# The last layer's down projection with tokens in rows, and the final norm started during it

## Chip, cores and metric

One core of a Trainium2 chip runs the whole program in one launch. The metric is the device time of one execution in microseconds, by the median of several runs. Five engines work beside each other and meet by semaphores: TensorE (PE, with its weight loads as PEld), VectorE (DVE), ScalarE (ACT), GpSimd (POOL), and SyncE (SP), which here issues the DMAs of weights and output.

## What is computed

A mixer block (`first_block`) over 256 tokens of width 1024, and behind it two transformer layers, each with three kinds of attention and an MLP, and a last RMS norm. All is float32. The part that matters here is the MLP of a layer and the final norm:

```
def _rmsnorm(x, g):
    xf = x.astype(jnp.float32)
    y = xf * lax.rsqrt(jnp.mean(xf * xf, axis=-1, keepdims=True) + NORM_EPS)
    return (y * g.astype(jnp.float32)).astype(x.dtype)
...
    h2 = _rmsnorm(x, g_mlp)
    x = x + jnp.square(jax.nn.relu(h2 @ w_up)) @ w_down
    return x
...
    return _rmsnorm(x, g_final)
```

`w_up` is 1024 x 4096 and `w_down` 4096 x 1024. The output has one row of 1024 numbers for each token.

## The kernel before

The residual lives in SBUF as `xr`, features in partitions: 8 tiles of 128 features, each 256 tokens wide. Weights come through a ring of three slots (`ring`), one chunk of 2 MB at a time; SP issues a chunk when the slot's last product has been read (L711). A layer's MLP has eight up chunks (512 hidden features each) and eight down chunks: two halves `h` of 512 output features, each over four quarters `q` of the hidden features.

From the third up chunk on, a chunk is multiplied by the seven-product scheme (Strassen's, in Winograd's form): weights and tokens are cut into quarters, `weight_sums` on VectorE makes sums of weight quarters in `wsum` (L2792 to 2797), `token_sums` those of tokens (L2768 to 2773), and `seven` on TensorE makes the products in the order 1, 6, 5, 7, 2, 3, 4 (L1383). In a product the weights are the operand that stands in the array (128 x 128) and 128 tokens stream past: two halves of output features by four tiles of depth, eight matmuls of 128 columns, into one PSUM bank with features in partitions. For the down projection the four quarters `q` add up in the same seven banks. Each float32 matmul is two records in the trace.

PSUM has eight banks, given out in the order of `plan_layer`, a list of (name, engine that empties it, banks). `take_bank` makes TensorE wait until the earlier user of the bank has been emptied. `dn0_1` is product 1 of half 0, and so on.

VectorE puts the products together. `hidden` does so for the up chunks (L2722 to 2732), and ScalarE squares the result (L1774, L1776). `added(h)` does so for the down projection and adds onto `xr` (L2741 to 2758); its last two steps wait for product 3 (L2754) and product 4 (L2758). ScalarE copies product 1 out of its bank first (L1957, `first_product`). VectorE runs `added(0)` between two `weight_sums`, and `added(1)` after everything else.

Then comes the final norm. TensorE waits until every bank is empty and transposes `xr` into four banks `fin{m}{n}` (m: 128 tokens, n: 512 features), four 128 x 128 transposes each (L1428). ScalarE squares each bank and adds up along the row (L2073, with a read of the accumulator), VectorE adds the two halves (L2893), ScalarE takes the root (L2077), VectorE the reciprocal (L2896), and scales both banks by it and by the gain into `fin` (L2899). This happens for m = 0 and then for m = 1. SP writes each 128 x 512 tile out when it is ready (L753), 256 KB each. The gain `g_final` was loaded earlier, behind the last weights (L742).

Of the kernel before, what the change touches and what calls it, by code (L numbers as in the profile page):

```python
# [339 lines left out]
def plan_layer():  # L340
# [20 lines left out]
    p += [(f"{g}_{m}", "A" if m == 1 else "D", 1) for g in [f"up{c}" for c in range(FIRST_SEVEN, 8)] + ["dn0", "dn1"] for m in PRODUCTS]  # L361
# [19 lines left out]
PLAN_END = [(f"fin{m}{n}", "D") for m in range(2) for n in range(2)]  # L381
# [7 lines left out]
def build(nc, a, out, first=True, second=True, dump=None):  # L389
# [3 lines left out]
    with ctx:  # L393
# [152 lines left out]
        ssq, rstdf = take(4, (2, 2)), take(2)  # L546
# [48 lines left out]
        fin = arena[:, base + KT * T:base + KT * T + 2 * D].rearrange("p (m n) -> p m n", m=2)  # L595
# [9 lines left out]
        ly = LayerPool(sem, "layer", [((g, l), e, n) for l in range(LAYERS) for g, e, n in plan_layer()], 0, NB)  # L605
        en = Banks(sem, "end", PLAN_END)

# [7 lines left out]
        def bank(b, g, l=None):  # L615
            return psum[:, b.bank(g) if l is None else b.bank(g, l), :]
# [59 lines left out]
        def _(sp):  # L676
# [527 lines left out]
        def layer_tensor(pe, l, take_bank, turn):  # L1204
# [164 lines left out]
            def seven(i, w, x, sums, bank_of, first, last):  # L1369
# [6 lines left out]
                for m in PRODUCTS:  # L1376
# [4 lines left out]
                    for n in range(2):  # L1381
                        for k in range(half):
                            mm = pe.matmul(b[:, n * P:(n + 1) * P], left[:, k, n * P:(n + 1) * P], right[:, k, :],  # L1383
                                           start=first and n == 0 and k == 0, stop=last and k == half - 1, skip_group_check=True)
# [10 lines left out]
            for c in range(FIRST_SEVEN, 8):  # L1395
# [3 lines left out]
                seven(c - FIRST_SEVEN, w, ht, [tok[:, n] for n in range(4)], lambda m: take_bank(ly, f"up{c}_{m}", l), True, True)  # L1399
            for h in range(2):  # L1400
                for q in range(4):
                    w = use_chunk(pe, n0 + N_IN + 13 + 4 * h + q, l)
                    if h == 0:
# [3 lines left out]
                               lambda m: bank(ly, f"dn{h}_{m}", l) if q else take_bank(ly, f"dn{h}_{m}", l), q == 0, q == 3)  # L1407
# [4 lines left out]
        def _(pe):  # L1412
# [231 lines left out]
            if second:  # L1644
# [3 lines left out]
                for m in range(2):  # L1648
                    for n in range(2):
                        b = take_bank(en, f"fin{m}{n}")  # L1650
                        for k in range(4):
                            mm = turn(b[:, k * P:(k + 1) * P], xr[:, 4 * n + k, m * P:(m + 1) * P])
                        mm.then_inc(en.filled, 1)


        def norm_scalar(act, b, g, squares, l, done, emptied, wait):
# [298 lines left out]
        def _(act):  # L1955
# [110 lines left out]
            if second:  # L2066
                for l in range(LAYERS):
                    layer_scalar(act, l, copy, done, emptied)
                act.activation(rsq[:, 0:1], one_, ACT.Sqrt)
                for m in range(2):  # L2070
                    for n in range(2):
                        en.wait_filled(act, f"fin{m}{n}")
                        act.activation(sq[:, 4 * m + 2 * n:4 * m + 2 * n + 2, :].rearrange("p a t -> p (a t)"),  # L2073
                                       bank(en, f"fin{m}{n}"), ACT.Square, accum_out=ssq[:, m, n:n + 1])
                    done("final_squares")
                    act.wait_ge(sem("final_sums"), m + 1)
                    act.activation(rstdf[:, m:m + 1], ssq[:, m, 0:1], ACT.Sqrt, bias=eps(NORM_EPS), scale=1.0 / D)  # L2077
                    done("final_roots")

# [427 lines left out]
        def layer_vector(dve, l, done, emptied, bc, fence):  # L2507
# [227 lines left out]
            def added(h):  # L2735

                x11, x12 = [xr[:, 4 * h:4 * h + 2, r] for r in (slice(0, P), slice(P, T))]
                x21, x22 = [xr[:, 4 * h + 2:4 * h + 4, r] for r in (slice(0, P), slice(P, T))]
                g = f"dn{h}"
                ly.wait_emptied(dve, f"{g}_1", l)  # L2740
                dve.tensor_tensor(x11, v1, x11, ALU.add)  # L2741
                emptied_all(dve.tensor_tensor(v2, product(g, 6), v1, ALU.add), 1)
                fence()
                p5 = product(g, 5)
                dve.tensor_tensor(v4, p5, v2, ALU.add)
                dve.tensor_tensor(x22, p5, x22, ALU.add)
                emptied_all(dve.tensor_tensor(v3, product(g, 7), v2, ALU.add), 2)
                fence()
                dve.tensor_tensor(x12, x12, v4, ALU.add)
                dve.tensor_tensor(x22, x22, v3, ALU.add)  # L2750
                dve.tensor_tensor(x21, x21, v3, ALU.add)
                emptied_all(dve.tensor_tensor(x11, product(g, 2), x11, ALU.add), 1)
                fence()
                emptied_all(dve.tensor_tensor(x12, product(g, 3), x12, ALU.add), 1)  # L2754
# [172 lines left out]
```

## Time and profile before

| what | value |
|---|---|
| median of 3 runs | 1595.86 us (1595.25 to 1596.62) |
| profiled execution | 1595.55 us |
| its span, first to last instruction | 1593.5 us |
| granted TensorE clock, mean | 0.985 |
| TensorE busy | 1528.8 us, 96% |
| weight loads busy | 1344.9 us, 84% |
| VectorE busy | 801.8 us, 50% |
| ScalarE busy | 336.4 us, 21% |
| GpSimd busy | 274.6 us, 17% |

The busy shares are means over stages with different limits. The chain of work that ended last gives the order in which things bound each other; a table by stage gives busy time and clock of one stretch. The granted clock is a share of full speed (1.00 is 2.4 GHz). The span ends when SP has seen the last write land.

### The profile page before, as it was taken

How to read it: one execution, taken by the hardware profiler on the slowest of the kernel's cores; microseconds unless marked ns; L12 is line 12 of the kernel's file. 1: busy time of each engine (PE TensorE's matmuls, PEld its weight loads, DVE VectorE, ACT ScalarE, POOL GpSimd, SP SyncE). 2: the span in 40 equal slices, each digit the busy share in tenths (PEclk: the TensorE clock that was granted, in tenths of full speed). 3: DMA queues.
4: the chain of work that ended last, by engine and by line, in shares of the span. 5: the costliest groups of instructions: out<-in, count | busy, mean ns of one | idle time of the engine just before them, and what ended most of it. 6: DMA issues, size and time to landing. Idle time of an engine off the chain costs nothing.

```text
span 1593.5 us, 32163 instructions
## 1 busy us (share of the span) xinstructions
PE 1528.8 (96%) x14083; PEld 1344.9 (84%) x14083; DVE 801.8 (50%) x1492; ACT 336.4 (21%) x712; POOL 274.6 (17%) x145
## 2 busy tenths in 40 slices
PE   7999999799799899999999999999999999999998
PEld 2667768688689688998888999998999888899997
DVE  2342334655653326667531866522766753176643
ACT  1102133533432301033400121000104340012000
POOL 3404001000000035762200000003566310000000
PEclk9999999899899999999999999999999999999999
DMA  9322330000002524433334444553443323344551
GB/s 350 113 69 90 107 132 3 2 3 16 5 15 95 134 106 159 159 109 131 132 110 155 159 159 165 183 158 107 159 159 132 134 107 130 134 159 167 182 183 39
DMA packets 110907, 191.68 MB, mean 120 GB/s; under 512 B 20888, under 2 KB 27296, under 8 KB 110640
## 3 DMA queue, kind: packets, MB, share of 16 engines
q1 hardware_dynamic: 109776, 188.29, 34.4%
q8 instruction: 111, 1.82, 0.5%
q0 software_dynamic: 960, 1.33, 0.3%
q14 instruction: 28, 0.23, 0.0%
q10 hardware_dynamic: 32, 0.01, 0.0%
HBM read 188.57 MB, written 1.05 MB: 119 GB/s over the span
## 4 chain that ended last, share of the span: by engine, by line
PE 85%; DVE 4%; PEld 3%; ACT 2%; issue 2%; DMA 2%; DVEq 1%; ACTq 1%; SPq 0%; PEldq 0%
PE psum L1383 22%; PE psum L1242 13%; PE psum L1217 13%; PE psum L939 6%; PE psum L864 4%; PE psum L1493 3%; PE psum L1238 3%; PEld psum L1512 2%; PE psum L1428 2%; PE psum L1100 2%; PE psum L1512 2%; PE psum L1532 1%; DMA arena<-in_x 1%; PE psum L1462 1%; PE psum L1307 1%
## 5 line engine op out<-in xcount | busy, mean ns | idle before, releaser
L1383 PEld LDWEIGHTS psum<-arena 128*128 128x128 f32 x3136 | 350.5, 192 | 0.1
L1383 PE MATMUL psum<-arena 128*128 128x128 f32 x3136 | 350.5, 274 | 0.0
L1242 PEld LDWEIGHTS psum<-arena 128*128 128x128 f32 x2240 | 254.3, 192 | 8.7 <-issue 8.0
L1242 PE MATMUL psum<-arena 128*128 128x128 f32 x2240 | 260.9, 275 | 0.0
L1957 ACT ACTIVATE arena<-psum 128x512 f32<-128x512 f32 (+6 forms) x238 | 116.1, 494 | 646.4 <-PE psum L1383 176.7
L1217 PE MATMUL psum<-arena 128*128 128x256 f32 x928 | 202.6, 379 | 0.0
L1217 PEld LDWEIGHTS psum<-arena 128*128 128x128 f32 x928 | 175.3, 189 | 25.6 <-issue 0.3
L817 POOL TENSOR_TENSOR arena<-arena 128x1024 f32<-128x1024 f32 x12 | 28.2, 2353 | 565.3 <-DMA arena<-in_w_in 516.1
L939 PEld LDWEIGHTS psum<-arena 64*64 64x64 f32 x3072 | 92.3, 134 | 6.6 <-issue 4.4
L939 PE MATMUL psum<-arena 64*64 64x64 f32 x3072 | 96.1, 219 | 1.4 <-issue 1.4
L1512 PE MATMUL psum<-arena 128*128 128x256 f32 x336 | 73.4, 379 | 0.8 <-issue 0.8
L1512 PEld LDWEIGHTS psum<-arena 128*128 128x128 f32 x336 | 63.2, 189 | 11.8 <-issue 2.8
L2792 DVE TENSOR_TENSOR arena<-arena 128x1024 f32<-128x1024 f32 x28 | 34.3, 1225 | 63.7 <-PE psum L1383 60.6
L864 PE MATMUL psum<-arena 128*128 128x256 f32 x256 | 58.9, 387 | 3.6 <-DVE arena L2254 3.5
L864 PEld LDWEIGHTS psum<-arena 128*128 128x128 f32 x256 | 48.7, 193 | 12.5 <-issue 3.8
L1428 PE MATMUL psum<-arena 128*128 128x128 f32 (+2 forms) x331 | 47.6, 283 | 11.4 <-DMA arena<-in_c_ctx 4.7
L1493 PE MATMUL psum<-arena 128*128 128x256 f32 (+1 forms) x176 | 56.6, 479 | 0.4 <-issue 0.3
L1428 PEld LDWEIGHTS psum<-arena 128*128 128x128 f32 (+2 forms) x331 | 38.4, 148 | 19.7 <-issue 12.4
L1493 PEld LDWEIGHTS psum<-arena 128*128 128x128 f32 x176 | 33.3, 191 | 23.2 <-issue 20.6
L1238 PE MATMUL psum<-arena 128*128 128x256 f32 x224 | 49.3, 380 | 0.0
L1238 PEld LDWEIGHTS psum<-arena 128*128 128x128 f32 x224 | 42.1, 189 | 6.4 <-issue 0.7
L2349 DVE COPY_PREDICATED arena<-arena,psum 128x256 f32<-128x256 int32 x60 | 27.7, 500 | 28.0 <-PE psum L939 27.3
(392 smaller groups left out, 1914.2 us busy)
## 6 DMA issues: line engine op xcount, KB each, us to landing
arena<-in_w_in SPq DMA_DIRECT2D x33, 2048.0 KB, 7.8
arena<-in_w_up SPq DMA_DIRECT2D x16, 2048.0 KB, 8.6
arena<-in_w_down SPq DMA_DIRECT2D x16, 2048.0 KB, 7.9
arena<-in_w_out SPq DMA_DIRECT2D x6, 2048.0 KB, 8.3
arena<-in_w_branch SPq DMA_DIRECT2D x6, 2048.0 KB, 7.6
arena<-in_mod_w SPq DMA_DIRECT2D x5, 2048.0 KB, 14.1
arena<-in_w_in SPq DMA_DIRECT2D x3, 1024.0 KB, 6.0
arena<-in_w_in SPq DMA_DIRECT2D x12, 256.0 KB, 4.7
```

The source lines that it names most:

```text
L864: mm = pe.matmul(b[:, i * T:(i + 1) * T], w[:, k, c0 + i * P:c0 + (i + 1) * P], raw[:, k, :], start=k == 0 and i == 0, stop=k == KT - 1, s ...
L939: mm = pe.matmul(b[r, u * HALF:(u + 1) * HALF], left(u, r), right[r, u, :], start=True, stop=True)
L1100: pe.matmul(b[:, t * T:(t + 1) * T], w[:, k, c:c + P], mix[:, k, :], start=k == 0 and t == 0, stop=False, skip_group_check=True)
L1217: mm = pe.matmul(b[:, i * T:(i + 1) * T], w[:, k, c:c + P], src[:, k, :], start=k == 0, stop=k == ks - 1)
L1238: mm = pe.matmul(b[:, 0:T], right[:, k, :], left[:, k, :], start=k == 0, stop=k == half - 1)
L1242: mm = pe.matmul(b[:, n * P:(n + 1) * P], left[:, k, n * P:(n + 1) * P], right[:, k, :], start=k == 0, stop=k == half - 1)
L1383: mm = pe.matmul(b[:, n * P:(n + 1) * P], left[:, k, n * P:(n + 1) * P], right[:, k, :], start=first and n == 0 and k == 0, stop=last and ...
L1428: return pe.transpose(dst, src, ident[0:n, 0:n])
L1493: mm = pe.matmul(b[:, n0:512], w[:, k, c0:c0 + P], xt[:, k, n0:512], start=k == 0, stop=k == KT - 1)
L1512: mm = pe.matmul(b[:, n * T:(n + 1) * T], left[:, k, n * P:(n + 1) * P], right[:, k, :], start=k == 0, stop=k == half - 1)
L1957: return act.activation(dst, src, ACT.Copy, scale=scale)
L2792: dve.tensor_tensor(s1, w21, w22, ALU.add)
```

## The change

In the last layer alone, the down projection is turned round: in `seven`, with `tokens_in_rows`, the token tiles stand in the array and 256 weight columns stream past, four matmuls of 256 columns for a product, and the result has tokens in partitions. For that the residual is transposed ahead of the down projection: TensorE makes 16 transposes into four new banks `row{m}{n}`, and ScalarE copies them back over the memory of `xr`, now seen as `rows` (2 x 1024, tokens in partitions). `added` works on slices of `rows`.

The final norm needs no transposes then. ScalarE squares the first 512 features after `added(0)`, and VectorE multiplies them by the gain there and then. Of the second half, ScalarE squares three quarters after product 3 has been added, and the last quarter after product 4. The root and the reciprocal are made once for both token tiles. ScalarE scales the two tiles of the first half, and VectorE those of the second half with the gain. SP writes the two tiles of the first half, then the two of the second.

```
+    if l == LAYERS - 1:
+        p += [(f"row{m}{n}", "A", 1) for m in range(2) for n in range(2)]
...
-        fin = arena[:, base + KT * T:base + KT * T + 2 * D].rearrange("p (m n) -> p m n", m=2)
+        rows = xr.rearrange("p k t -> p (k t)").rearrange("p (m n) -> p m n", m=2)
...
-                for m in range(2):
-                    for n in range(2):
-                        en.wait_emptied(sp, f"fin{m}{n}")
-                        sp.dma_start(out[0, m * P:(m + 1) * P, n * 512:(n + 1) * 512], fin[:, m, n * 512:(n + 1) * 512]).then_inc(s_out, 16)
+                for n, ready in enumerate(("first_half_scaled", "second_half_scaled")):
+                    for m in range(2):
+                        sp.wait_ge(sem(ready), m + 1)
+                        sp.dma_start(out[0, m * P:(m + 1) * P, n * 512:(n + 1) * 512], rows[:, m, n * 512:(n + 1) * 512]).then_inc(s_out, 16)
...
-                    for n in range(2):
+                    for n in range(1 if tokens_in_rows else 2):
                         for k in range(half):
...
+                            if tokens_in_rows:
+                                mm = pe.matmul(b[:, 0:T], right[:, k, :], left[:, k, :], start=first and k == 0, stop=last and k == half - 1,
+                                               skip_group_check=True)
...
+            if l == LAYERS - 1:
+                for m in range(2):
+                    for n in range(2):
+                        b = take_bank(ly, f"row{m}{n}", l)
+                        for k in range(4):
+                            mm = turn(b[:, k * P:(k + 1) * P], xr[:, 4 * n + k, m * P:(m + 1) * P])
+                        mm.then_inc(ly.filled, 1)
...
+        def final_squares(act, slot, x, total):
+            n = x.shape[1]
+            act.activation(sq[:, slot:slot + n // T, :].rearrange("p a t -> p (a t)"), x, ACT.Square, accum_out=total)
...
+            if l == LAYERS - 1:
+                ly.wait_filled(act, "row11", l)
+                for m in range(2):
+                    for n in range(2):
+                        emptied(ly, copy(rows[:, m, 512 * n:512 * n + 512], bank(ly, f"row{m}{n}", l)))
+                done("rows_ready")
             first_product("dn0")
             act.wait_ge(sem("mlp_added"), 4 * l + 2)
+            if l == LAYERS - 1:
+                act.activation(rsq[:, 0:1], one_, ACT.Sqrt)
+                for m in range(2):
+                    final_squares(act, 2 * m, rows[:, m, 0:512], ssq[:, 0, m:m + 1])
+                done("final_squares")
             first_product("dn1")
...
+                act.wait_ge(sem("mlp_added"), 4 * LAYERS - 1)
+                final_squares(act, 4, rows[:, 1, 512:1024], ssq[:, 1, 1:2])
+                final_squares(act, 6, rows[:, 0, 512:768], ssq[:, 1, 0:1])
+                act.wait_ge(sem("mlp_added"), 4 * LAYERS)
+                final_squares(act, 7, rows[:, 0, 768:1024], ssq[:, 2, 0:1])
+                done("final_squares")
+                act.wait_ge(sem("final_sums"), 1)
+                act.activation(rstdf, ssq[:, 0, :], ACT.Sqrt, bias=eps(NORM_EPS), scale=1.0 / D)
+                done("final_roots")
+                act.wait_ge(sem("first_half_gained"), 1)
+                act.wait_ge(sem("final_inverses"), 1)
                 for m in range(2):
...
+                    act.activation(rows[:, m, 0:512], rows[:, m, 0:512], ACT.Copy, scale=rstdf[:, m:m + 1]).then_inc(sem("first_half_scaled"), 1)
...
+            if l == LAYERS - 1:
+                dve.wait_ge(sem("final_gain_landed"), 16)
+                dve.wait_ge(sem("final_squares"), 1)
+                for m in range(2):
+                    dve.tensor_tensor(rows[:, m, 0:512], rows[:, m, 0:512], gfb[:, 0:512], ALU.mult)
+                done("first_half_gained")
             added(1)
...
+                dve.wait_ge(sem("final_squares"), 2)
+                dve.tensor_tensor(ssq[:, 0, :], ssq[:, 0, :], ssq[:, 1, :], ALU.add)
+                fence()
+                dve.tensor_tensor(ssq[:, 0, 0:1], ssq[:, 0, 0:1], ssq[:, 2, 0:1], ALU.add)
+                done("final_sums")
+                dve.wait_ge(sem("final_roots"), 1)
+                dve.reciprocal(rstdf, rstdf)
+                done("final_inverses")
                 for m in range(2):
...
+                    dve.scalar_tensor_tensor(rows[:, m, 512:1024], rows[:, m, 512:1024], rstdf[:, m:m + 1], gfb[:, 512:1024],
+                                             ALU.mult, ALU.mult).then_inc(sem("second_half_scaled"), 1)
```

## Rows read from the trace of the kernel before

**Rows 1.** Chain of waits, from 1408 us on: start us, us, what.

```profile
1408.89 175.10 PE psum L1383 x1568
...
1584.02 0.43 DVE arena L2758
...
1584.59 0.64 PE psum L1428 x4
...
1586.64 0.16 DVE arena L2893
...
1586.87 0.29 ACT arena L2077
...
1587.22 0.16 DVE arena L2896
...
1587.47 1.41 DVE arena L2899 x2
```

**Rows 2.** Table by stage: stretch, length; per engine busy (instructions); clock, DMA.

```profile
1483.95:1584.00 100.05, 100.03 (x896) 99.84 (x895) 45.09 (x54) 2.21 (x6) 0.00 (x0) 1.00 0.37 132
...
667.65:679.86 12.21, 12.21 (x59) 10.43 (x57) 11.02 (x26) 0.38 (x1) 9.07 (x4) 1.00 0.49 173
```

**Rows 3.** Timeline of TensorE: start us, us, engine, line [idle before].

```profile
693.90 0.82 PE L1428 MATMUL psum<-arena 128*128 128x128 f32 x6
694.55 1.95 PE L1242 MATMUL psum<-arena 128*128 128x128 f32 x16
...
1584.59 1.94 PE L1428 MATMUL psum<-arena 128*128 128x128 f32 x16 [0.61 <-DVE arena L2758]
```

**Rows 4.** Timeline of VectorE and ScalarE, 1480 to 1524 us.

```profile
1480.20 0.43 DVE L2722 TENSOR_TENSOR arena<-psum,arena 128x256 f32<-128x256 f32 x1 [0.19 <-issue]
1480.71 0.42 DVE L2725 TENSOR_TENSOR arena<-psum,arena 128x256 f32<-128x256 f32 x1
...
1481.54 0.42 DVE L2728 TENSOR_TENSOR arena<-psum,arena 128x256 f32<-128x256 f32 x1
...
1485.17 0.63 ACT L1776 ACTIVATE arena<-arena 128x512 f32<-128x512 f32 x1
...
1523.27 0.38 ACT L1957 ACTIVATE arena<-psum 128x256 f32<-128x256 f32 x1 [37.48 <-PE psum L1383]
```

**Rows 5.** Timeline from 1573 us on, and the output writes' durations in ns.

```profile
1573.78 0.42 DVE L2741 TENSOR_TENSOR arena<-arena 128x256 f32<-128x256 f32 x1 [11.30 <-ACT arena L1957]
...
1585.84 0.59 ACT L2073 ACTIVATE arena<-psum 128x512 f32<-128x512 f32 x1
...
1588.25 3.12 SPq L753 DMA_DIRECT2D out<-arena  x4
...
L753 SPq DMA_DIRECT2D out<-arena x4: 332/338/361, 1588.2 to 1591.0; - x4
```

**Rows 6.** Groups by line: shapes xcount | busy us, mean ns | idle before.

```profile
L1664 ACT ACTIVATE arena<-arena 128x256 f32<-128x256 f32 x24 | 8.6, 409 | 141.1 <-DVE arena L2702 132.4 <-DVEq L2835 8.7
...
L2899 DVE SCALAR_TENSOR_TENSOR arena<-psum,arena 128x512 f32<-128x512 f32 x4 | 2.8, 746 | 0.2
```

**Rows 7.** DMA rate, 1588 to 1594 us, 40 slices of 0.15 us.

```profile
GB/s 0 0 0 0 0 0 0 164 396 382 410 369 355 396 410 382 232 0 0 0 0 164 396 382 410 341 396 382 410 382 232 0 0 0 0 0 0 0 0 0
```

**Rows 8.** The gain's load: issue on SP; KB and us to landing.

```profile
1546.91 0.58 SPq L742 DMA_DIRECT2D arena<-in_g_final  x1
...
arena<-in_g_final SPq DMA_DIRECT2D x1, 512.0 KB, 8.6
```

**Rows 9.** Table by stage, for stretches with transposes; columns as in rows 2.

```profile
49.18:52.24 3.06, 3.06 (x16) 3.06 (x17) 1.88 (x4) 2.38 (x6) 0.00 (x0) 0.58 1.01 400
52.24:56.00 3.76, 3.76 (x17) 3.24 (x17) 1.00 (x2) 1.70 (x2) 2.35 (x1) 0.89 0.64 228
...
690.22:704.24 14.02, 14.02 (x129) 13.26 (x128) 10.20 (x18) 5.66 (x20) 6.80 (x3) 1.00 0.43 151
...
1584.60:1586.60 2.00, 1.93 (x16) 1.69 (x16) 0.00 (x0) 1.27 (x4) 0.00 (x0) 1.00 0.00 0
```

More of the change, by code:

```diff
@@ L360, in plan_layer @@
     p += [(f"up{n}", "A", 1) for n in range(2, 2 * FIRST_SEVEN)]
-    p += [(f"{g}_{m}", "A" if m == 1 else "D", 1) for g in [f"up{c}" for c in range(FIRST_SEVEN, 8)] + ["dn0", "dn1"] for m in PRODUCTS]
+    p += [(f"up{c}_{m}", "A" if m == 1 else "D", 1) for c in range(FIRST_SEVEN, 8) for m in PRODUCTS]
+    if l == LAYERS - 1:
+        p += [(f"row{m}{n}", "A", 1) for m in range(2) for n in range(2)]
+    p += [(f"dn{h}_{m}", "A" if m == 1 else "D", 1) for h in range(2) for m in PRODUCTS]
     return p
@@ L545, in build @@
         nmx, sums, rsum = [take(8, (2, 2, 2)) for _ in range(3)]
-        ssq, rstdf = take(4, (2, 2)), take(2)
+        ssq, rstdf = take(6, (3, 2)), take(2)
         top8 = take(16, (2, 8))
@@ L604, in build @@
         rd = Banks(sem, "read", PLAN_READ)
-        ly = LayerPool(sem, "layer", [((g, l), e, n) for l in range(LAYERS) for g, e, n in plan_layer()], 0, NB)
-        en = Banks(sem, "end", PLAN_END)
+        ly = LayerPool(sem, "layer", [((g, l), e, n) for l in range(LAYERS) for g, e, n in plan_layer(l)], 0, NB)
         s_slot = [sem(f"slot{s}_landed") for s in range(SLOTS)]
@@ L1368, in layer_tensor, with seven @@
             raw_tiles(pe, pieces, range(KT - 2, KT), "raw2_ready", l)
-            def seven(i, w, x, sums, bank_of, first, last):
+            def seven(i, w, x, sums, bank_of, first, last, tokens_in_rows=False):
                 s1, s2, s4 = [wsum[:, i % 2, n] for n in range(3)]
@@ L1380, in seven @@
                     b = bank_of(m)
-                    for n in range(2):
+                    for n in range(1 if tokens_in_rows else 2):
                         for k in range(half):
-                            mm = pe.matmul(b[:, n * P:(n + 1) * P], left[:, k, n * P:(n + 1) * P], right[:, k, :],
-                                           start=first and n == 0 and k == 0, stop=last and k == half - 1, skip_group_check=True)
+                            if tokens_in_rows:
+                                mm = pe.matmul(b[:, 0:T], right[:, k, :], left[:, k, :], start=first and k == 0, stop=last and k == half - 1,
+                                               skip_group_check=True)
+                            else:
+                                mm = pe.matmul(b[:, n * P:(n + 1) * P], left[:, k, n * P:(n + 1) * P], right[:, k, :],
+                                               start=first and n == 0 and k == 0, stop=last and k == half - 1, skip_group_check=True)
                             if m == 4 and n == 0 and k == 0:
@@ L1406, in layer_tensor @@
                     mm = seven(8 - FIRST_SEVEN + 4 * h + q, w, x, (hid1[:, q], hid2[:, q], token_halves(x)[1], hid4[:, q]),
-                               lambda m: bank(ly, f"dn{h}_{m}", l) if q else take_bank(ly, f"dn{h}_{m}", l), q == 0, q == 3)
+                               lambda m: bank(ly, f"dn{h}_{m}", l) if q else take_bank(ly, f"dn{h}_{m}", l), q == 0, q == 3, l == LAYERS - 1)
                     if q < 3:
@@ L1647, in _ @@
                 ly.wait_all(pe)
[L1648 to L1653, printed above, removed]
         def norm_scalar(act, b, g, squares, l, done, emptied, wait):
@@ L2735, in added @@
             def added(h):
-                x11, x12 = [xr[:, 4 * h:4 * h + 2, r] for r in (slice(0, P), slice(P, T))]
-                x21, x22 = [xr[:, 4 * h + 2:4 * h + 4, r] for r in (slice(0, P), slice(P, T))]
+                if l == LAYERS - 1:
+                    shaped = lambda v: v.rearrange("p a t -> p (a t)")
+                    x11, x21 = [rows[:, 0, 512 * h + o:512 * h + o + T] for o in (0, T)]
+                    x12, x22 = [rows[:, 1, 512 * h + o:512 * h + o + T] for o in (0, T)]
+                    if h == 0:
+                        dve.wait_ge(sem("rows_ready"), 1)
+                else:
+                    shaped = lambda v: v
+                    x11, x12 = [xr[:, 4 * h:4 * h + 2, r] for r in (slice(0, P), slice(P, T))]
+                    x21, x22 = [xr[:, 4 * h + 2:4 * h + 4, r] for r in (slice(0, P), slice(P, T))]
@@ L2739, in added @@
+                w1, w2, w3, w4 = [shaped(v) for v in (v1, v2, v3, v4)]
+                half_sum = lambda g, m: shaped(product(g, m))
                 g = f"dn{h}"
                 ly.wait_emptied(dve, f"{g}_1", l)
-                dve.tensor_tensor(x11, v1, x11, ALU.add)
-                emptied_all(dve.tensor_tensor(v2, product(g, 6), v1, ALU.add), 1)
+                dve.tensor_tensor(x11, w1, x11, ALU.add)
+                emptied_all(dve.tensor_tensor(w2, half_sum(g, 6), w1, ALU.add), 1)
                 fence()
-                p5 = product(g, 5)
@@ L2757, in added @@
                     gained(dve, next_gain, "raw1_ready", (4 * h, 4 * h + 1))
-                emptied_all(dve.tensor_tensor(x21, x21, product(g, 4), ALU.subtract), 1)
+                emptied_all(dve.tensor_tensor(x21, x21, half_sum(g, 4), ALU.subtract), 1)
                 done("mlp_added")
```

38 lines of the change are left out of this document (10 added, 28 removed).

## Prediction

> **What bounds the kernel now.** I read the chain of waits first, from its end. It shows one long piece of TensorE, the products of halves at L1383 without a break for 175.10 us (1568 matmuls), and then, from 1584.02 us, a handover between engines: VectorE's last residual sum, TensorE's transposes, ScalarE's squares, VectorE's sum of squares, ScalarE's root, VectorE's reciprocal and scaling, and all that again for the second half of the tokens [rows 1]. So two stretches of the last layer matter: the down projection, where TensorE is the bound, and the tail behind it, where nothing is busy for long. The table by stage gives the first: 100.05 us at granted clock 1.00, TensorE busy 100.03 of it [rows 2]. The tail runs from 1584.02 to the span's end at 1593.5, 9.48 us. The profiled execution took 1595.55 us, 2.05 more than its span, and the runs' median is 1595.86, 0.31 above it. The sum below is made on the profiled execution and then moved by 0.31.
>
> **Part 1, the products turned round.** 56 products (2 halves, 4 chunks, 7 products) are made of 8 matmuls of 128 columns before, and of 4 of 256 after; each is two records in the trace (896 = 56 x 8 x 2). Before, a product takes 100.05 / 56 = 1.787 us. The turned form is in the trace already: the seven products of the va chunk, tokens in rows, take 12.21 us [rows 2], 1.744 us each, at the same clock. 56 x 0.042 = **2.37 us less**. The ends are zero (the pace stays at 1.787) and 2.4. I take 2.37, since the nearest row has the same operand shapes, and the weights of the array are loaded half as often. The waits for weight sums don't decide: VectorE, which makes them, then idles 11.30 us in the last chunks [rows 5].
>
> **Part 2, the residual's transposes in front of it.** Sixteen 128x128 transposes go between the last up chunk and the down projection, in TensorE's unbroken piece, so all of their time is on the path. In the attention six of them between products take from 693.90 to 694.55, 0.108 us each, so 1.73 us for sixteen. At the end of the kernel before, sixteen took 1.94 with the last one's way through the array [rows 3]. I take **1.85 us more**, with 1.73 to 1.95 as ends.
>
> Around it two waits are added. TensorE's transposes wait for PSUM banks, the third and fourth for those of up7's products 6 and 5; VectorE takes product 6 from 1480.20, and the two sums that follow at once free 5 and 7 near 1482, ahead of 1483.95 when up7 ends [rows 4]. Behind them wait dn0's products, of which the fifth to seventh need the banks of the transposes. ScalarE frees these behind the squares of up7, which end at 1485.80 [rows 4]: by four copies of at most 0.63 us, from the end of the transposes, that is at 1488.4 for the last. dn0's fifth product starts at 1483.95 + 1.85 + 4 x 1.744 = 1492.8. Spare: 4.4 us; without it TensorE waits one for one. ScalarE has nothing else then: it idles 37.48 us up to 1523.27 [rows 4].
>
> **Part 3, what moves beside the down projection, cost nothing.** The residual sums of half 0 keep their number and shape. First-half squares, and the gains multiplied in, stand on ScalarE after dn0 and on VectorE after its last weight sums, before 1573.78; two squares and two products of 512 columns, at most 0.75 us each [rows 4, 6], fit into the 11.30 us there [rows 5]. The gain vector must have landed: issued 1546.91, 8.6 us to landing, so 1555.5 [rows 8]. If that cover went, added(1) would start late, but has 10 us to spare. ScalarE's squares of three quarters of the second half (0.63 + 0.41 and the accumulator's read) follow product 3's sum, one product (1.744) ahead of the end: 1.05 + 0.3 us, done as product 4 arrives [rows 4, 6]. SP waits only for the output by then.
>
> **Part 4, the tail.** Counted from the start of the last residual sum, L2758. Before: 0.43 for it, transposes, squares, two rounds of root and scaling; the first write is issued at 4.23 (1588.25), the last at 7.0 (1591.0), and the span ends 2.5 after that [rows 1, 5].
> After: sum ends 0.43. Handover to ScalarE 0.07 (VectorE's end at 1586.80 to ScalarE's start at 1586.87 [rows 1]), square of 256 columns 0.41 [rows 6]: 0.91. Accumulator read and handover to VectorE 0.21 (square ends 1585.84 + 0.59, sum starts 1586.64 [rows 1, 5]): 1.12. First small sum 0.16, drain 0.08 to 0.10 (as between 1480.20 + 0.43 and 1480.71 [rows 4]), second 0.16: 1.54. Handover and root 0.07 + 0.29: 1.90; handover and reciprocal 0.06 + 0.16: 2.12 [rows 1]. Then both engines scale: ScalarE two tiles of 0.63 from 2.19, ends 2.82 and 3.45; VectorE two of 0.75 [rows 6], overlapping as the pair of 1.41 does [rows 1], from 2.21, ends 2.96 and 3.62.
> So scaling ends 3.62 instead of 7.0. But the writes don't follow it. SP issues at 2.85, 3.48, 3.82 and 4.16 (0.34 each [rows 5]). The DMA row, in slices of 0.15 us, shows that before, each pair of writes moves 0.52 MB in 1.35 us at near 390 GB/s. The data starts within the first slice that shows any, by its rate at 1589.14, 0.89 us after the issue; that of the second pair ends by the same reckoning at 1592.59, 0.91 before the span's end [rows 7]. Four writes issued 1.3 us apart in all take 4 x 0.675 = 2.70 us in a row: data from 3.74 to 6.44, span end 7.35. That is **2.13 us less** than 9.48. If writes in flight together went faster than pairs did, the floor is the last issue plus 2.47, 6.63: 2.85 less. If each write paid a gap of 0.1 us, 1.8 less.
>
> **Sum.** -2.37 + 1.85 - 2.13 = **-2.65 us**: profiled execution 1592.9, median 1593.2. The ends give -2.37 + 1.73 - 2.85 = -3.5 and, with the pace unchanged and gaps between writes, 0 + 1.95 - 1.8 = +0.15.
>
> A rule is weighed here against the row. Before, the transposes at the end run right behind the products, 16 in 1.94 us [rows 3], at granted clock 1.00 [rows 9]. The Trainium skill (TensorE: Matmul & The Clock Gate, Part 4: PE-mode transpose) has it that the high clock does not engage for transposes. By that rule part 2 would cost more than 1.85, and what follows could too, as in rival C; the row does not agree with it.
>
> **The rivals.**
> A. *The writes overlap.* The four writes are bounded by their issue, not by bytes: -2.37 + 1.73 - 2.85 = -3.5, so 1592.4; with a somewhat quicker handover -4. For it: issues stand only 0.34 apart. Against it: within a pair the rate stays at 341 to 410 GB/s, most slices above 380 [rows 7], so the pairs look bound by bytes.
> B. *The pace is not gained.* The down products stay at 1.787, as TensorE's L1383 stream has no gaps to give back, or the transposes' gain is spent on them: +1.85 - 2.13 = -0.3, so 1595.6. For it: the va stretch is only 12.21 us long. Against it: it shows 1.744 at the same clock.
> C. *The clock falls at the transposes.* Slower side. At 49.18 us sixteen transposes run at granted clock 0.58 and take 3.06 us, and the products behind them at 0.89 for 3.76 us more [rows 9]. There TensorE came from a stretch of small work and waits; here it comes from 75 us of products without a break (1408.89 to 1483.95). Price: 3.06 - 1.85 = 1.2 us for the transposes, and half of every microsecond of products at 1.2 GHz. It decides from 2.9 us of such products on, where 1.2 + 1.45 eats the 2.65; with 6 us of them the time is -2.65 + 1.2 + 3.0 = +1.55, 1597.4, and past +0.2% from 9.3 us on. Against it: the attention, with six transposes every 10 us, shows clock 1.00, and so do the sixteen at the end of the kernel before [rows 9].
> D. *The tail isn't shortened.* The change might put the new squares on the path instead of beside it (if product 3's sum came late). Then the tail grows by 1.3 us and the total is -1.35, 1594.5; this lies inside the range.
>
> **How the numbers follow.** 0.2% of 1595.86 is 3.2 us, about what a measurement of this kernel can tell from no change. Forecast 0.55 (of which 0.08 lies past -3.2, by terms that each come out 0.2 better), A 0.18, B 0.13, D 0.06, C 0.08. Faster by over 0.2%: 0.08 + 0.18 + 0.02 for a shorter handover = 0.28. Slower: 0.05, the part of C with a long fall of the clock, and 0.02 for a wait that I don't see, 0.07. Within 0.2%: 0.65. The forecast's own range is 1592.3 to 1594.2. The range for 8 in 10 takes in A, D and B: 1591.5 to 1595.7.
>
> **What would show it.** In the trace after: the stretch of 56 products at 97.7 us (part 1; B if 100); sixteen transposes ahead of it within 1.95 us with no idle time and granted clock 1.00 (part 2; C if lower); TensorE's last matmul near 1583.4; from the last residual sum to the first write 2.85 us, and four writes as one block of data of 2.7 us (A if shorter); no idle time on TensorE for a bank in dn0. The forecast is wrong if the tail takes more than 8 us or the products' pace is above 1.77.

## The result, and the profile after

The changed kernel takes 1587.98 us (median of 4 runs, 1585.51 to 1590.43) against 1596.0 of the kernel before: ratio 0.9949, 95% interval 0.9934 to 0.9965. Forecast were 1593.2 us and 2.65 us less; it is 8.0 less, below the range of 1591.5 to 1595.7. The profiled execution of the changed kernel spans 1588.6 us, 4.9 less than before's 1593.5.

The chain of waits of the changed kernel, from the last layer's up products on (start us, us, what; ACTq is time at ScalarE's sequencer):

```profile
1407.54 75.04 PE psum L1388 x672
1482.58 1.75 PE psum L1440 x16
1484.33 96.87 PE psum L1385 x448
...
1581.22 0.42 DVE arena L2790
...
1581.72 0.42 ACT arena L1676
1582.14 0.12 ACTq L1980
...
1582.76 0.30 ACT arena L2096
...
1583.11 0.17 DVE arena L2934
```

It answers to [rows 1]. The 16 transposes (L1440) take 1.75 us, with no gap on either side. The 56 products turned round (L1385) take 96.87 us against 100.05 in [rows 2]. From the last residual sum (L2790) there is one round of root and reciprocal, and the span ends 7.4 us later, against 9.48. The table by stage (columns as in rows 2) gives the clock:

```profile
1482.58:1484.33 1.75, 1.75 (x18) 1.75 (x16) 1.51 (x2) 1.25 (x3) 0.00 (x0) 1.00 0.38 26
1484.33:1581.20 96.87, 96.85 (x448) 84.58 (x447) 44.76 (x55) 5.42 (x16) 0.00 (x0) 1.00 0.37 135
1581.20:1588.60 7.40, 0.00 (x0) 0.00 (x0) 2.32 (x6) 2.14 (x5) 0.00 (x0) 0.76 0.37 142
```

The clock is 1.00 through transposes and products. The writes on SP (with the shortest, median and longest duration in ns, and the first and last start), and the DMA rate from 1580 to 1589 us in slices of 0.225 us, which answer to [rows 5, 7]:

```profile
1584.14 1.96 SPq L754 DMA_DIRECT2D out<-arena  x4
...
L754 SPq DMA_DIRECT2D out<-arena x4: 343/409/461, 1584.1 to 1585.6; - x4
...
GB/s 0 0 0 0 0 0 0 0 0 0 0 0 0 0 0 0 0 0 0 0 0 0 255 382 410 355 382 419 328 419 364 383 401 364 201 0 0 0 0 0
```

The first write is issued 2.92 us after L2790 starts, the last 4.4 us after it, and the four make one block of data of some 2.7 us.

From the start of L1388 to the span's end the changed kernel needs 181.06 us, the kernel before 184.61 (1408.89 to 1593.5): 3.55 us less. But the up products start at 1407.54 instead of 1408.89, so 1.35 us come from ahead of anything that was meant to change. They lie in the second layer's attention. The timeline of the kernel before there (POOL is GpSimd, summing weight quarters for the gates; L2647 is VectorE scaling a pair of heads' attention weights, four instructions; L1351 is TensorE's product with the values):

```profile
1271.38 2.00 POOL L846 TENSOR_TENSOR arena<-arena 128x1024 f32<-128x1024 f32 x1 [9.39 <-DVEq L2835]
...
1273.61 2.36 POOL L834 TENSOR_TENSOR arena<-arena 128x1024 f32<-128x1024 f32 x1 [0.24 <-issue]
...
1276.12 2.00 POOL L838 TENSOR_TENSOR arena<-arena 128x1024 f32<-128x1024 f32 x1
...
1276.25 4.77 DVE L2647 TENSOR_SCALAR arena<-arena 128x128 f32<-128x128 f32 x4
...
1278.30 2.38 POOL L840 TENSOR_TENSOR arena<-arena 128x1024 f32<-128x1024 f32 x1 [0.18 <-issue]
...
1287.09 0.88 PE L1351 MATMUL psum<-arena 128*64 128x256 f32 x8 [1.21 <-ACT arena L1957]
```

And of the changed kernel, the same instructions (lines moved by the diff):

```profile
1271.31 2.36 POOL L847 TENSOR_TENSOR arena<-arena 128x1024 f32<-128x1024 f32 x1 [9.39 <-DVEq L2873]
...
1273.91 2.36 POOL L835 TENSOR_TENSOR arena<-arena 128x1024 f32<-128x1024 f32 x1 [0.24 <-issue]
...
1276.18 2.76 DVE L2669 TENSOR_SCALAR arena<-arena 128x128 f32<-128x128 f32 x4
...
1276.42 2.16 POOL L839 TENSOR_TENSOR arena<-arena 128x1024 f32<-128x1024 f32 x1
...
1284.26 2.36 DVE L2669 TENSOR_SCALAR arena<-arena 128x128 f32<-128x128 f32 x4
...
1285.74 0.87 PE L1352 MATMUL psum<-arena 128*64 128x256 f32 x8
```

Alone, such a group of four takes 1.01 us (shown under x10_before_later_sums). Before, VectorE comes to it at 1276.25, 0.13 after GpSimd began a sum, and is done at 1281.02, behind two sums. After, GpSimd's sum of 2.00 us takes 2.36, the following ones start later, VectorE comes before the next one has begun, and its group takes 2.76. Its next group meets a sum, and TensorE's wait of 1.21 us for ScalarE at L1351 is gone. So this stage became faster with a GpSimd instruction that became slower. The new order doesn't always win, though. In the first layer of the same execution VectorE comes 0.23 us ahead of the sum, too, and there its group takes 4.93 us:

```profile
760.66 4.93 DVE L2669 TENSOR_SCALAR arena<-arena 128x128 f32<-128x128 f32 x4
...
760.89 2.00 POOL L839 TENSOR_TENSOR arena<-arena 128x1024 f32<-128x1024 f32 x1
```

What tips it there, no run here shows. The code of these instructions is not in the diff. What is in the diff is a line that the prediction did not price:

```
-        ssq, rstdf = take(4, (2, 2)), take(2)
+        ssq, rstdf = take(6, (3, 2)), take(2)
```

Every tile allocated behind `ssq` stands 8 bytes further. The last is `spare_sum`, from which GpSimd's last gate sum (L846) reads for the last two gate chunks of each layer. The four executions of L846 that read it take 2.00 us before and 2.36 after; the other eight take 2.36 in both.

### The profile page after: what moved, and what is told of

The parts are those of the page before. It is cut to its first block, busy times and chain, and to the rows that moved or that the text cites. A ratio compares the mean times of both kernels' runs of the same rounds, so it can differ in the third digit from the quotient of the medians.

```text
span 1588.6 us, 31275 instructions
## 1 busy us (share of the span) xinstructions
PE 1524.6 (96%) x13635; PEld 1328.9 (84%) x13635; DVE 800.8 (50%) x1491; ACT 339.8 (21%) x719; POOL 276.2 (17%) x145
## 4 chain that ended last, share of the span: by engine, by line
PE 85%; DVE 4%; PEld 3%; ACT 2%; issue 2%; DMA 2%; DVEq 1%; ACTq 1%; SPq 0%; PEldq 0%
PE psum L1388 16%; PE psum L1243 14%; PE psum L1218 13%; PE psum L1385 6%; PE psum L940 6%; PE psum L865 3%; PE psum L1505 3%; PE psum L1239 3%; PEld psum L1524 2%; PE psum L1440 2%; PE psum L1101 2%; PE psum L1524 2%; PE psum L1544 1%; PE psum L1308 1%; DMA arena<-in_x 1%
## 5 line engine op out<-in xcount | busy, mean ns | idle before, releaser
L1243 PEld LDWEIGHTS psum<-arena 128*128 128x128 f32 x2240 | 254.3, 192 | 8.7 <-issue 8.0
L1243 PE MATMUL psum<-arena 128*128 128x128 f32 x2240 | 260.9, 275 | 0.0
L1388 PEld LDWEIGHTS psum<-arena 128*128 128x128 f32 x2240 | 250.4, 192 | 0.1
L1388 PE MATMUL psum<-arena 128*128 128x128 f32 x2240 | 250.5, 274 | 0.0
L1218 PE MATMUL psum<-arena 128*128 128x256 f32 x928 | 202.6, 379 | 0.0
L1218 PEld LDWEIGHTS psum<-arena 128*128 128x128 f32 x928 | 175.3, 189 | 25.6 <-issue 0.3
L1385 PE MATMUL psum<-arena 128*128 128x256 f32 x448 | 97.0, 379 | 0.0
L1385 PEld LDWEIGHTS psum<-arena 128*128 128x128 f32 x448 | 84.8, 190 | 11.9
L1524 PE MATMUL psum<-arena 128*128 128x256 f32 x336 | 73.4, 379 | 0.8 <-issue 0.8
L1524 PEld LDWEIGHTS psum<-arena 128*128 128x128 f32 x336 | 63.2, 189 | 11.8 <-issue 2.8
L865 PE MATMUL psum<-arena 128*128 128x256 f32 x256 | 58.9, 388 | 3.6 <-DVE arena L2276 3.5
L865 PEld LDWEIGHTS psum<-arena 128*128 128x128 f32 x256 | 48.6, 192 | 12.7 <-issue 3.8
L1440 PE MATMUL psum<-arena 128*128 128x128 f32 (+2 forms) x331 | 47.8, 284 | 11.0 <-DMA arena<-in_c_ctx 4.9
L1440 PEld LDWEIGHTS psum<-arena 128*128 128x128 f32 (+2 forms) x331 | 38.9, 149 | 19.2 <-issue 11.9
L1505 PEld LDWEIGHTS psum<-arena 128*128 128x128 f32 x176 | 32.9, 189 | 23.1 <-issue 20.6
L1239 PE MATMUL psum<-arena 128*128 128x256 f32 x224 | 49.3, 380 | 0.0
```

The costliest lines, as they stand in the source:

```text
L865: mm = pe.matmul(b[:, i * T:(i + 1) * T], w[:, k, c0 + i * P:c0 + (i + 1) * P], raw[:, k, :], start=k == 0 and i == 0, stop=k == KT - 1, s ...
L1218: mm = pe.matmul(b[:, i * T:(i + 1) * T], w[:, k, c:c + P], src[:, k, :], start=k == 0, stop=k == ks - 1)
L1239: mm = pe.matmul(b[:, 0:T], right[:, k, :], left[:, k, :], start=k == 0, stop=k == half - 1)
L1385: mm = pe.matmul(b[:, 0:T], right[:, k, :], left[:, k, :], start=first and k == 0, stop=last and k == half - 1, skip_group_check=True)
L1440: return pe.transpose(dst, src, ident[0:n, 0:n])
L1505: mm = pe.matmul(b[:, n0:512], w[:, k, c0:c0 + P], xt[:, k, n0:512], start=k == 0, stop=k == KT - 1)
```

## Experiments

Times are medians; ratios are to the kernel before on the same chip, with their 95% interval. "Steps" are the distances between the starts of TensorE's scores (L1307 of before) of one pair of heads and the next in the timeline; the one from the tenth pair to the eleventh is 9.15 us in both layers of the kernel before. In the first profiled execution of the changed kernel it is 9.31 in the first layer and 7.88 in the second.

**x1_after_again.** The changed kernel, unaltered.

> The changed kernel once more, unaltered. The trace pair so far: the changed part, from the start of the last layer's up products to the span's end, is 181.06 us against 184.61, 3.55 us shorter; 1.35 us more come from ahead of it, in the second layer's attention. Theory 1 (addresses): six columns for ssq instead of four move every later tile by 8 bytes, among them the buffer from which GpSimd's last gate sum reads; that sum takes 2.36 us instead of 2.00, and VectorE's scalings (L2647 of before) meet GpSimd's sums at another moment. Then the median is 1586 to 1590 again, at least 2 us below the 1592.4 that the changed part alone gives. Theory 2 (chance): who comes first of VectorE and GpSimd differs from run to run in any kernel. Then the median lies anywhere from 1586 to 1593, and the kernel before has such a spread too.

1589.35 us (6 runs, 1586.63 to 1591.03), ratio 0.9961 (0.9949 to 0.9973). This time the step is 7.87 in both layers, and the sums take 2.37 us: the span is 1584.8. From the seven-product part of the first layer to the attention of the second there are 1.7 us less, too; that is taken up with x8_mixed. The changed kernel's runs differ by up to 5 us. Of the 3.8 us between the two traced executions 1.4 are the first layer's step and 1.7 this stretch; the other 0.7 lie ahead of the first layer's attention.

**x2_old_addresses.** The change with the old addresses.

```
-        ssq, rstdf = take(6, (3, 2)), take(2)
+        ssq, rstdf = take(4, (2, 2)), take(2)
-                final_squares(act, 7, rows[:, 0, 768:1024], ssq[:, 2, 0:1])
+                final_squares(act, 7, rows[:, 0, 768:1024], nmx[:, 0, 0, 0:1])
-                dve.tensor_tensor(ssq[:, 0, 0:1], ssq[:, 0, 0:1], ssq[:, 2, 0:1], ALU.add)
+                dve.tensor_tensor(ssq[:, 0, 0:1], ssq[:, 0, 0:1], nmx[:, 0, 0, 0:1], ALU.add)
```

> The changed kernel, with ssq at its old four columns and the third pair of sums in a tile that is not in use any more (nmx), so that every other tile has its old address. Theory 1 (addresses): GpSimd's last gate sum takes 2.00 us again, the attention runs as in the kernel before, and the time is that of before less 3.55: 1592.4, within 0.8. Theory 2 (chance): as the run of the changed kernel beside it. Theory 3 (code): the change of instructions itself, fewer of them on TensorE, moves the attention: 1586 to 1590 as the changed kernel.

1591.77 us (12 runs), ratio 0.9980 (0.9972 to 0.9989): 3.3 us less than before, close to the 3.55 of the changed part in the trace. Its timeline in the second layer shows the attention of the kernel before:

```profile
1271.12 2.00 POOL L847 TENSOR_TENSOR arena<-arena 128x1024 f32<-128x1024 f32 x1 [9.39 <-DVEq L2873]
...
1275.99 4.78 DVE L2669 TENSOR_SCALAR arena<-arena 128x128 f32<-128x128 f32 x4
...
1286.84 0.88 PE L1352 MATMUL psum<-arena 128*64 128x256 f32 x8 [1.23 <-ACT arena L1977]
```

**x3_before_moved.** The kernel before with that one line of `ssq` and nothing else.

```
-        ssq, rstdf = take(4, (2, 2)), take(2)
+        ssq, rstdf = take(6, (3, 2)), take(2)
```

> The kernel before with ssq of six columns and nothing else changed: later tiles move by 8 bytes. Theory 1 (addresses): GpSimd's last gate sum takes 2.36 us, the attention runs as in the changed kernel, and the time is 1588.0 + 3.55 = 1591.5, from 1589 to 1594.7 by the spread of the changed kernel's runs. Theories 2 and 3: 1596, as the kernel before.

1591.66 us (9 runs), ratio 0.9981 (0.9972 to 0.9991): 3.4 us less without any of the change. Its timeline:

```profile
1268.13 2.37 POOL L846 TENSOR_TENSOR arena<-arena 128x1024 f32<-128x1024 f32 x1 [9.39 <-DVEq L2835]
...
1273.00 2.75 DVE L2647 TENSOR_SCALAR arena<-arena 128x128 f32<-128x128 f32 x4
...
1273.25 2.16 POOL L838 TENSOR_TENSOR arena<-arena 128x1024 f32<-128x1024 f32 x1
...
1282.56 0.88 PE L1351 MATMUL psum<-arena 128*64 128x256 f32 x8
```

The two gains add up: 0.9980 x 0.9981 = 0.9961, the ratio of x1_after_again beside them.

**x4_before_moved_64.** The kernel before, moved by 64 bytes.

```
         ssq, rstdf = take(4, (2, 2)), take(2)
+        take(16)
```

> The kernel before with 16 unused columns behind ssq: later tiles move by 64 bytes instead of 8. Theory 1 with the step of an address deciding (its place within a line of 64 bytes): GpSimd's last gate sum takes 2.00 us and the time is 1596.0 as before. Theory 1 with any move deciding: another time, 1590 to 1595. Theories 2 and 3: 1596.

1595.18 us (11 runs), ratio 1.0001 (0.9992 to 1.0010). The sum takes 2.00 us, the group 4.78:

```profile
1271.21 2.00 POOL L847 TENSOR_TENSOR arena<-arena 128x1024 f32<-128x1024 f32 x1 [9.39 <-DVEq L2836]
...
1276.08 4.78 DVE L2648 TENSOR_SCALAR arena<-arena 128x128 f32<-128x128 f32 x4
```

A move by 64 bytes does nothing that these runs can tell. Theories 2 (chance) and 3 (code) fall with x2 to x4 as what sets the two kernels apart; chance keeps a part in which way a layer of the changed kernel falls (9.31 or 7.87).

**x5_spare_moved and x6_spare_back.** Which tile it is: x2_old_addresses with `spare_sum` alone moved by 8 bytes, and the changed kernel with `spare_sum` alone put back on its old place within 64 bytes.

```
+        take(2)
         spare_sum = take(half * T)
```

and, from the changed kernel,

```
+        take(14)
         spare_sum = take(half * T)
```

> The changed kernel with every tile at its old address (as in x2_old_addresses, 1591.8 against 1595.1) but one: spare_sum, the last tile, stands 8 bytes further. GpSimd's last gate sum of the last two gate chunks reads it. Theory 1, narrowed to this tile: that sum takes 2.36 us in place of 2.00, VectorE's scaling groups (4.77 + 1.01 us) become 2.75 + 2.36, the attention steps of 9.16 us become 7.87, and the time falls from 1591.8 to that of the changed kernel, 1588 to 1590. Rival: another tile that moved (wi, top8, fc to fn) does it: 1591.8 stays.

> The changed kernel with 14 unused columns ahead of spare_sum: this tile stands 64 bytes behind its place in the kernel before, all others between ssq and it 8 bytes further, as in the changed kernel. Theory 1, narrowed to this tile: the sum takes 2.00 us, VectorE's scalings wait through two of GpSimd's sums (4.77 us), and the time is 1591.8. Rival, another tile: 1588 to 1590.

1585.90 us (5 runs), ratio 0.9952 (0.9940 to 0.9965), some 2 us below what was expected, and 1591.47 us (9 runs), ratio 0.9976 (0.9966 to 0.9986). In their timelines the sum takes 2.37 us and 2.00, and VectorE's group follows it. First x5, then x6:

```profile
1268.65 2.37 POOL L848 TENSOR_TENSOR arena<-arena 128x1024 f32<-128x1024 f32 x1 [9.39 <-DVEq L2874]
...
1273.53 2.76 DVE L2670 TENSOR_SCALAR arena<-arena 128x128 f32<-128x128 f32 x4
```

```profile
1269.30 2.00 POOL L848 TENSOR_TENSOR arena<-arena 128x1024 f32<-128x1024 f32 x1 [9.39 <-DVEq L2874]
...
1274.18 4.77 DVE L2670 TENSOR_SCALAR arena<-arena 128x128 f32<-128x128 f32 x4
```

It is this tile. The traces with it on its old place, or 64 bytes behind (before, x2, x4 and x6), show the step at 9.15 to 9.17 in all eight layers. Those with it 8 bytes further and the start of GpSimd's sums unaltered (the changed kernel, x1, x3, x5, x7, x8, x11 and x12) show 7.87 or 7.88 in 13 of 16 layers, and 9.30 to 9.32 in the first layer of the changed kernel, x8 and x11.

**x7_one_port.** VectorE's scaling with its elements in another order.

```
-                            dve.tensor_scalar(wgt[:, s, x, o:o + w], pp[:, s, x, o:o + w], rsum[:, s, x, m:m + 1], None, ALU.mult)
+                            dve.tensor_scalar(crossed(wgt[:, s, x, o:o + w]), crossed(pp[:, s, x, o:o + w]), rsum[:, s, x, m:m + 1], None, ALU.mult)
```

Here `crossed` is `v.rearrange("p (a b) -> p b a", a=2)`.

> The changed kernel, with the elements of VectorE's scaling of the attention weights taken in another order (two halves by turns), so that neither operand is read or written in steps of one element; the result is the same. If VectorE is held off by GpSimd in these instructions because they run two elements at a time and need what GpSimd's sums hold, they now take 0.3 to 0.5 us each whatever GpSimd does: a group of four about 1.3 us in place of 2.65, 3.4, 4.35, 2.75 or 4.9. The attention steps that are above 9.66 and 7.87 lose 0.5 to 2 us each, 3 to 4 us in a layer, and the time is 1580 to 1585, with a smaller spread. Rival: the waits come from something else (the fences, the engine's order): groups as before or 0.3 us longer, and the time 1588 to 1592.

1588.75 us (5 runs), ratio 0.9959 (0.9946 to 0.9973). The rival was right about the time and the groups: they take 1.16 us alone and 2.93 and 2.33 where they meet GpSimd, held as before:

```profile
1274.49 2.93 DVE L2672 TENSOR_SCALAR arena<-arena 128x128 f32<-128x128 f32 x4
```

That steps of one element are what makes VectorE wait is not borne out. The Trainium skill (SBUF — State Buffer, SBUF: two separate sides) says that VectorE, in certain forms, and GpSimd take turns at a shared pair of ports, which one instruction holds to its end. The groups of 4.77 us, which end right behind GpSimd's second sum, agree with such turns; which form needs the ports no run here shows.

**x10_before_later_sums.** The kernel before with the collision taken away in another manner: GpSimd starts the last chunk's sums one set of attention weights later.

```
                         if c == GATES - 1:
-                            gp.wait_ge(sem("weights_ready"), l * len(PAIRS) + 8)
+                            gp.wait_ge(sem("weights_ready"), l * len(PAIRS) + 9)
```

> The kernel before with that one number changed (GpSimd's last gate sums behind the ninth set of attention weights instead of the eighth), all addresses as they were, so GpSimd's sum stays at 2.00 us. If the gain of 3.4 us that 8 bytes gave (x3_before_moved) came by the collision of GpSimd and VectorE, it is had here without a moved address: the step of 9.15 us becomes 7.87 in both layers, 2.6 us, or 3.4 to 4.3 where the clock doesn't fall in the second layer: 1591 to 1593. Rival: the longer sum or the address itself does it in another way: 1595, as before.

1593.53 us (12 runs), ratio 0.9983 (0.9972 to 0.9993). The addresses and the sum of 2.00 us are those of the kernel before. VectorE's group now runs alone, and the step is 7.87 in both layers:

```profile
1272.92 2.00 POOL L846 TENSOR_TENSOR arena<-arena 128x1024 f32<-128x1024 f32 x1 [9.39 <-DVEq L2835]
...
1277.80 1.01 DVE L2647 TENSOR_SCALAR arena<-arena 128x128 f32<-128x128 f32 x4
...
1287.36 0.87 PE L1351 MATMUL psum<-arena 128*64 128x256 f32 x8
```

By medians this is 2.7 us less, where 2.6 were expected from the two steps, so it is the collision that costs, not the address itself. The traced execution (1595.89) shows the two steps' gain but has lost it elsewhere: its first layer's 4-column matmuls (L1225) start at 595.81 us against 591.27 in the kernel before, behind a granted clock of 0.91 from 300 to 500 us against 0.93.

**x8_mixed.** The changed kernel with two groups of matmuls of the projections taken by turns.

```
-            tokens("wi", w, 2 * P, 4)
-            b = take_bank(ly, "fl", l)
-            for k in range(KT):
-                mm = pe.matmul(b[0:FOX_ROWS, 0:T], w[:, k, 260:260 + FOX_ROWS], ht[:, k, :], start=k == 0, stop=k == KT - 1)
+            bw, b = take_bank(ly, "wi", l), take_bank(ly, "fl", l)
+            for j in range(2 * KT):
+                m, k = divmod(j, KT)
+                mm = pe.matmul(bw[:, m * 4:m * 4 + 4], ht[:, k, m * P:(m + 1) * P], w[:, k, 2 * P:2 * P + 4], start=k == 0, stop=k == KT - 1)
...
+                if j % 2:
+                    k = j // 2
+                    mm = pe.matmul(b[0:FOX_ROWS, 0:T], w[:, k, 260:260 + FOX_ROWS], ht[:, k, :], start=k == 0, stop=k == KT - 1)
```

> The changed kernel, with the 16 matmuls of 4 columns (wi) and the 8 of 256 columns (fl) taken by turns, two and one, instead of one group after the other. In the trace of the kernel before the fl group takes 5.35 us at granted clock 0.67 behind 3.5 us of 4-column matmuls, and in two of the runs 3.67 at 1.00 in the second layer. If the clock falls for the stretch of narrow matmuls, it stays at 1.00 now in both layers: 1.68 us less in each layer where it fell, 3.4 us less than the changed kernel beside it at most, 1.7 at least. Rival: the fall comes from something else, such as the place in time: no difference from the changed kernel (1588 to 1590).

1586.37 us (5 runs, 1585.03 to 1587.06), ratio 0.9945 (0.9933 to 0.9958). The table by stage of the kernel before, for the narrow matmuls and the group behind them in the second layer, then of x3_before_moved, then of x8_mixed:

```profile
1106.70:1110.20 3.50, 3.50 (x34) 3.50 (x32) 0.00 (x0) 0.38 (x1) 1.37 (x1) 1.00 0.05 19
1110.20:1115.40 5.20, 5.20 (x19) 3.18 (x19) 0.17 (x1) 0.00 (x0) 5.05 (x3) 0.67 0.00 0
```

```profile
1105.10:1108.60 3.50, 3.50 (x33) 3.47 (x32) 0.00 (x0) 0.38 (x1) 1.93 (x1) 1.00 0.03 12
1108.60:1112.20 3.60, 3.60 (x19) 2.45 (x19) 0.17 (x1) 0.00 (x0) 3.45 (x3) 1.00 0.00 0
```

```profile
591.40:597.66 6.26, 6.26 (x45) 5.45 (x46) 0.17 (x1) 0.18 (x1) 5.91 (x3) 1.00 0.00 0
1105.00:1111.24 6.24, 6.24 (x45) 5.43 (x45) 0.17 (x1) 0.16 (x1) 5.91 (x3) 1.00 0.00 0
```

Behind 3.5 us of 4-column matmuls the clock is 0.67 in the kernel before, a mean of time at 1.2 and time at 2.4 GHz, and 1.00 in x3, all of it at 2.4; the stretches are 1.6 us apart in length, for the same code. Mixed, both groups take 6.26 us at 1.00 in both layers, against 8.7 with the fall and 7.1 without. So part of the runs' spread is that fall. In the second layer it came in all six traces with a first-layer step of 9.15 or more (before, the changed kernel, x2, x4, x6 and x11) and stayed away in x1, x3, x5, x7 and x12, where that step is 7.87. But x10 has 7.87 and the fall, so the attention's step alone doesn't settle it. In the first layer it stayed away in x10 alone. The 1.7 to 3.4 us that were expected of mixing are not seen in the medians: by them, x8_mixed and the changed kernel can't be told apart (0.9945 against 0.9949, and 0.9961 when it was run again).

**x9_best.** The changed kernel with the edits of x8_mixed and x10_before_later_sums.

> The changed kernel with the narrow matmuls mixed (as in x8_mixed) and GpSimd's sums for the last gate chunk started one step later: behind the ninth set of attention weights instead of the eighth, so that VectorE's scaling of the ninth (4.9 or 2.75 us when it meets GpSimd's sums) runs alone, 1.0 us. TensorE needs these sums some 12 us later. If the collision is what decides, the attention step of 9.16 to 9.3 us is 7.87 in both layers in every run: 1584 to 1586, the spread below 2 us, and 0.6 to 1.3 less than x8_mixed. Rival: the sums now come late for TensorE, or collide with something else: 1587 or more.

1585.60 us (5 runs, 1582.73 to 1586.64), ratio 0.9941 (0.9928 to 0.9954): the lowest of all, its interval overlapping those of x8_mixed and the changed kernel. The step is 7.87 in both layers of the trace. The spread is 3.9 us, not below 2 as expected, and only one execution was traced: whether the collision or the fall comes back in the others, or something else makes them differ, is open.

**x11_late_squares and x12_two_writes.** The tail, one run each: three quarters of the second half's squares put back behind the last sum, and two writes instead of four.

```
-                act.wait_ge(sem("mlp_added"), 4 * LAYERS - 1)
+                act.wait_ge(sem("mlp_added"), 4 * LAYERS)
                 final_squares(act, 4, rows[:, 1, 512:1024], ssq[:, 1, 1:2])
                 final_squares(act, 6, rows[:, 0, 512:768], ssq[:, 1, 0:1])
-                act.wait_ge(sem("mlp_added"), 4 * LAYERS)
```

```
                         sp.wait_ge(sem(ready), m + 1)
+                        if m:
+                            continue
...
-                sp.wait_ge(s_out, 64)
+                sp.wait_ge(s_out, 32)
```

> The changed kernel with ScalarE's squares of the other three quarters of the second half behind the last residual sum, too, instead of one product ahead of it. By the prediction's tail they are hidden in the changed kernel and cost 0.63 + 0.41 us here and nothing else: from the last residual sum to the span's end 8.4 to 8.5 us in place of 7.4. Rival: the tail is bound by something beside the chain (the writes' bytes alone): 7.4 stays.

> The changed kernel with two of its four output writes, those of the first 128 tokens; the other half of the output is left unwritten. SP keeps all four waits. If the writes are bound by bytes, as the prediction has it, the data takes 1.35 us instead of 2.7 and the tail is 6.0 to 6.1 us in place of 7.4. If by their issue (0.34 each, rival A), it ends 2.47 us behind the last issue, some 6.7.

The chains of waits, from the last residual sum on, of x11 (span 1587.5) and of x12 (span 1584.6), and the latter's two writes on SP:

```profile
1579.06 0.42 DVE arena L2789
...
1579.57 0.63 ACT arena L1676
1580.20 0.92 ACTq L1980
```

```profile
1578.52 0.42 DVE arena L2792
...
1579.02 0.42 ACT arena L1678
1579.43 0.12 ACTq L1982
```

```profile
L756 SPq DMA_DIRECT2D out<-arena x2: 343/352/361, 1581.4 to 1582.0; - x2
```

ScalarE holds the chain for 0.63 + 0.92 us in the one and 0.42 + 0.12 in the other. To the span's end it is 1587.5 - 1579.06 = 8.4 us and 1584.6 - 1578.52 = 6.1 us. Both were expected within 0.1. The squares are worth 8.4 - 7.4, about 1.0 us. The writes' experiment decides less than was expected of it. Its last write is issued at 1582.0, 3.5 us behind the last residual sum and not 4.2, so rival A, with 2.47 behind the last issue, gives 6.0 as well. What tells them apart is the changed kernel itself: its last of four writes is issued 4.4 us behind that sum, so A gives 6.9. By bytes it is 2.92 + 0.89 + 2.70 + 0.91 = 7.4, and 7.4 was measured, with one block of data without a gap. So the writes are bound by bytes.

## Why the prediction was wrong, point by point

*The step that failed* is not one of its four parts but what the sum leaves out. The prediction's part 3 prices "what moves beside the down projection" at nothing and looks only there; the sum takes everything ahead of the last layer's down projection as it was. The line that grows `ssq` by two columns is in the diff, and it moves a tile that GpSimd reads in the attention of both layers. x3_before_moved shows what that line alone does: 0.9981, about 3.4 us. Its trace shows 1.3 us in each layer's attention (steps of 9.15 to 7.87) and 1.7 us in the second layer's narrow matmuls, where the clock did not fall in this execution. How far that second term follows from the address is not shown, and neither is why 8 bytes make the sum slower.

*Part 1* had the right mechanism and was mis-sized: -2.37 forecast, 96.87 - 100.05 = -3.18 measured, outside the 0 to 2.4 that it allowed. The pace was worked out from a stretch of seven products with its handover to the next work in it: 12.21 us over 56 records is 218 ns [rows 2]. In the trace of that stretch, record follows record at 216 ns, and only the last waits 0.3 us for the work behind it. The down projection has 448 in a row at 216. 56 x (1.787 - 1.730) = 3.2.

*Part 2* held: 1.75 us for the transposes against 1.85, no wait for a bank, clock 1.00. Rival C (the clock falls at the transposes) did not come. The rule of the Trainium skill that was weighed there (TensorE: Matmul & The Clock Gate, Part 4: PE-mode transpose) is not borne out here: the row of the changed kernel shows 16 transposes, 1.75 us, at granted clock 1.00 between products. No run here shows a longer stretch of transposes between products. Rival B (the pace is not gained) fell with the 96.87.

*Part 4* held: 7.4 us against 7.35. Rival A falls by the changed kernel's own trace, 7.4 us where it gives 6.9; x12 agrees with both. Rival D falls by x11: put on the path, the squares cost about 1.0 us.

So the parts that were priced give -3.18 + 1.75 - 2.08 = -3.5 us where -2.65 was forecast, and x2_old_addresses measures -3.3 with the old addresses; 1595.9 - 3.5 = 1592.4 would have been inside the range. The address takes it out of the range: 3.3 and 3.4 us make 6.7 of the 8.0, and the changed kernel run again (x1) is 6.2 less by its ratio. The last 1.3 us are no more than the spread of four runs. The chance of 0.65 on "within 0.2%" was too high already by part 1, which carried the sum past the bound of 3.2 us.

## What to carry to other kernels

Read a diff for what it allocates, too: a tile that grows by 8 bytes moves every tile behind it, and an engine that is nowhere near the bound can change who waits for whom. Where a time moves more than its parts can explain, test the old code with the new addresses and the new code with the old ones; here that took two runs. A pace for a long stretch should come from the distance between neighbours, not from a short stretch with its ends.

## What was not expected of the hardware

GpSimd's sum of 128 x 1024 takes 2.00 us or 2.36 by the place of one operand within 64 bytes: 2.00 at the old place and 64 bytes behind it, 2.36 when it stands 8 bytes further. In these kernels the slower form is the better one. TensorE's granted clock fell to about 0.67 behind 3.5 us of matmuls with 4 columns, in which the engine counts as busy throughout, in 18 of the 24 such stretches traced and not in the other six.
